# Reordering norm, router and output projection of a hybrid block, and halving the last tile

## The edit

The norm of a tile follows its own stream tile at once. The projection of a tile is cut so that the features of tile t - 1 are transposed three quarters through tile t, and its router follows at the end of tile t. The router takes the features as the stationary operand and the 16 columns of its weights as the moving one, and writes all tiles' logits side by side into one bank, so the logit copy and the eight transposes back go. The gatings of the heads lie elsewhere among the tiles. The last tile goes through VectorE's scale and add in two halves. The exponential's table is touched ahead of its use. The first expert's two halves of features have a bank each, and its first product waits for the first half alone.

```diff
--- before.py
+++ after.py
@@ -248,7 +248,6 @@
         wr = ot("wr", [P, KT, NE])
         aff = ot("aff", [P, NT // 2, 2, 32])
         eaff = ot("eaff", [P, NT, NE])
-        lgT = ot("lgT", [NE, NT, P])
         srt = ot("srt", [P, 2, NT])
         affT = ot("affT", [64, T // 2])
         topv = ot("topv", [64, CAP])
@@ -377,8 +376,6 @@
         h2_t = sem("h2_t")
         h2_c = sem("h2_c")
         rt_done = sem("rt_done")
-        lg_c = sem("lg_c")
-        lg_t = sem("lg_t")
         ex_arg = sem("ex_arg")
         ex_done = sem("ex_done")
         aff_ready = sem("aff_ready")
@@ -474,8 +471,12 @@
 
         def hbank(n):
 
-            return 4 + n % 2 if n < 4 else 6
-
+            return 4 + n % 2 if n < 4 else 4
+
+
+        def fbank(e, r):
+
+            return 6 if isinstance(e, int) and e == 0 and r == 1 else 7
 
         def col(kind, d, c0):
 
@@ -682,7 +683,7 @@
 
             for m in range(EC):
                 if m < ESLOT:
-                    sp.wait_ge(op_done, NT)
+                    sp.wait_ge(op_done, NT + 1)
                 else:
                     sp.wait_ge(lo_done, 2 * (m - ESLOT + 1))
                 load(0, m)
@@ -961,19 +962,18 @@
             gated_high(2)
             head_roots(1)
             head_scale(4)
+            gated_high(3)
+            head_scale(5)
 
             def feature_copy(t):
                 act.wait_ge(h2_t, t + 1)
                 if t >= 2:
                     act.wait_ge(rt_done, t - 1)
-                act.activation(h2T[:, t % 2], two(4, 6).rearrange("p (k t) -> p k t", k=KT),
+                act.activation(h2T[:, t % 2], two(6, 8).rearrange("p (k t) -> p k t", k=KT),
                                ACT.Copy).then_inc(h2_c, 1)
 
-            def logit_copy(t):
-                act.wait_ge(rt_done, t + 1)
-                act.activation(lgT[:, ORDER[t], :], ps[0:NE, 7, 0:P], ACT.Copy).then_inc(lg_c, 1)
-
-            for t in range(NT):
+            def stream_square(t):
+
                 act.wait_ge(x2_ready, t + 1)
                 act.dma_start(stream[ORDER[t] * P:(ORDER[t] + 1) * P, :], x2[t % 2][:]).then_inc(x2_out[t % 2], 16)
                 if t >= 1:
@@ -981,21 +981,31 @@
                 link(act.activation(h2[:, t % 2], x2[t % 2][:], ACT.Square, accum_out=stat[:, 0, t:t + 1]))
                 act.activation(stat[:, 1, t:t + 1], stat[:, 0, t:t + 1], ACT.Sqrt, bias=epsc[:],
                                scale=1.0 / D).then_inc(ss2_ready, 1)
+
+            def features_out(t):
+
+                act.wait_ge(h2_ready, t + 1)
+                act.dma_start(ffn_in[ORDER[t] * P:(ORDER[t] + 1) * P, :], h2[:, t % 2, :]).then_inc(h2_out[t % 2], 16)
+
+            for t in range(NT):
+                if t >= 4:
+                    feature_copy(t - 1)
+                stream_square(t)
+                if t < 2:
+                    head_scale(t + 6)
+                    gated_high(t + 4)
+                elif t == 2:
+                    feature_copy(0)
+                    feature_copy(1)
+                elif t == 3:
+                    feature_copy(2)
+                if 3 <= t < 5:
+                    gated_high(t + 3)
                 if t >= 1:
-                    act.wait_ge(h2_ready, t)
-                    act.dma_start(ffn_in[ORDER[t - 1] * P:(ORDER[t - 1] + 1) * P, :], h2[:, (t - 1) % 2, :]).then_inc(h2_out[(t - 1) % 2], 16)
-                    feature_copy(t - 1)
-                if t >= 2:
-                    logit_copy(t - 2)
-                if t + 5 < NT:
-                    head_scale(t + 5)
-                if t + 3 < NT:
-                    gated_high(t + 3)
-            act.wait_ge(h2_ready, NT)
-            act.dma_start(ffn_in[ORDER[NT - 1] * P:(ORDER[NT - 1] + 1) * P, :], h2[:, (NT - 1) % 2, :]).then_inc(h2_out[(NT - 1) % 2], 16)
-            logit_copy(NT - 2)
+                    features_out(t - 1)
+            act.activation(stat[:, 3, 0:1], epsc[:], ACT.Exp)
+            features_out(NT - 1)
             feature_copy(NT - 1)
-            logit_copy(NT - 1)
             act.wait_ge(ex_arg, 1)
             act.activation(eaff[:], eaff[:], ACT.Exp).then_inc(ex_done, 1)
 
@@ -1004,7 +1014,7 @@
 
                 act.wait_ge(xe_t, 2 * e + r + 1)
                 hk = KT // 2
-                act.activation(xeh[:, r * hk:(r + 1) * hk], ps[:, 7, :].rearrange("p (k t) -> p k t", k=hk),
+                act.activation(xeh[:, r * hk:(r + 1) * hk], ps[:, fbank(e, r), :].rearrange("p (k t) -> p k t", k=hk),
                                ACT.Copy).then_inc(xeh_done, 1)
 
             def split_high(e, m, first):
@@ -1326,9 +1336,7 @@
 
                 pe.wait_ge(hn_ready, n + 1)
                 if n >= 2:
-                    pe.wait_ge(ym_ready, min(n, 4) - 1 if n < 5 else n)
-                if n == 4:
-                    pe.wait_ge(op_free, 1)
+                    pe.wait_ge(ym_ready, n - 1 if n < 5 else n)
                 for h in range(H):
                     last = pe.transpose(ps[:, hbank(n), h * P:(h + 1) * P], hs[:, ORDER[n], h], ident[:])
                 last.then_inc(hn_t, 1)
@@ -1362,13 +1370,10 @@
                         last = out_product(t, n, k)
                 last.then_inc(op_done, 1)
 
-            def out_projection(t):
-                pe.wait_ge(ym_lo, t + 1)
-                pe.wait_ge(op_free, t - 1)
-                for n in range(2):
-                    for k in range(KT):
-                        last = out_product(t, n, k)
-                last.then_inc(op_done, 1)
+            def out_part(t, n, ks):
+                for k in ks:
+                    last = out_product(t, n, k)
+                return last
 
             pe.wait_ge(yg_lo, H)
             pe.wait_ge(state_up, NSU)
@@ -1381,8 +1386,8 @@
             head_turn(1)
             out_first(1, range(2, H))
             head_turn(2)
+            head_turn(3)
             out_rest(0)
-            head_turn(3)
             out_rest(1)
             head_turn(4)
             out_rest(2)
@@ -1393,9 +1398,9 @@
                 if t >= 1:
                     pe.wait_ge(h2_c, t)
                 else:
-                    pe.wait_ge(ym_ready, 4)
+                    pe.wait_ge(op_free, 1)
                 for k in range(KT):
-                    last = pe.transpose(ps[:, 4 + k // 4, k % 4 * P:(k % 4 + 1) * P],
+                    last = pe.transpose(ps[:, 6 + k // 4, k % 4 * P:(k % 4 + 1) * P],
                                         h2[:, t % 2, k * P:(k + 1) * P], ident[:])
                 last.then_inc(h2_t, 1)
 
@@ -1403,24 +1408,40 @@
                 pe.wait_ge(h2_c, t + 1)
                 if t == 0:
                     pe.wait_ge(op_in, 16 * 5)
-                if t >= 1:
-                    pe.wait_ge(lg_c, t)
+                    pe.wait_ge(ym_ready, 4)
                 for k in range(KT):
-                    last = mm(ps[0:NE, 7, 0:P], wr[:, k, :], h2T[:, t % 2, k], k == 0, k == KT - 1)
+                    last = mm(ps[:, 5, ORDER[t] * NE:(ORDER[t] + 1) * NE], h2T[:, t % 2, k], wr[:, k, :],
+                              k == 0, k == KT - 1)
                 last.then_inc(rt_done, 1)
 
-            for t in range(2, NT + 2):
-                if 3 <= t < NT:
-                    out_projection(t)
-                    if t + 3 < NT:
-                        head_turn(t + 3)
-                to_features(t - 2)
-                route(t - 2)
-
-            pe.wait_ge(lg_c, NT)
-            for n in range(NT):
-                last = pe.transpose(ps[:, 6, n * NE:(n + 1) * NE], lgT[:, n, :], ident[0:NE, 0:NE])
-            last.then_inc(lg_t, 1)
+
+            for t in range(3, NT):
+                pe.wait_ge(ym_lo, t + 1)
+                pe.wait_ge(op_free, t - 1)
+                half = out_part(t, 0, range(KT))
+                if t == NT - 1:
+                    half.then_inc(op_done, 1)
+                if t == 3:
+                    to_features(0)
+                out_part(t, 1, range(H))
+                if t == 3:
+                    route(0)
+                    to_features(1)
+                else:
+                    to_features(t - 1)
+                out_part(t, 1, range(H, KT)).then_inc(op_done, 1)
+                if t == 3:
+                    route(1)
+                    to_features(2)
+                    head_turn(6)
+                    route(2)
+                else:
+                    if t == 4:
+                        head_turn(7)
+                    route(t - 1)
+            to_features(NT - 1)
+            route(NT - 1)
+
             pe.wait_ge(aff_ready, 1)
             for n in range(NT // 2):
                 last = pe.transpose(ps[0:64, 0, n * P:(n + 1) * P], aff[:, n].rearrange("p a e -> p (a e)"), ident[:])
@@ -1433,19 +1454,20 @@
             def features(e, r):
 
                 pe.wait_ge(xe_in, e * 16 + 16)
-                if isinstance(e, int) and e == 0 and r == 0:
+                if isinstance(e, int) and e == 0:
                     pe.wait_ge(idx_ready, 1)
```

(65 more changed lines are left out.)

## The program it belongs to

```python
y = jnp.concatenate([y_g, o * h], axis=-1) @ w_out         # output projection
x = x + g * y
h2 = rms_norm(x, norm_ffn_g) * (1.0 + sc2) + sh2
aff = softmax(einsum('bnd,de->bne', h2, w_router))          # router
gate, idx = top_k(swapaxes(aff, 1, 2), capacity)            # 128 tokens per expert
xe = h2[idx]
ye = (silu(xe @ w_gate) * (xe @ w_up)) @ w_down * gate
x = x + g2 * scatter_add(idx, ye)
out = rms_norm(x, final_g)
```

## Where the time went without the edit

| | |
|---|---|
| median of three runs | 1795.7 us (1795.26 to 1799.47) |
| the profiled execution, and its span | 1796.74 us, 1794.9 us |
| TensorE, VectorE, ScalarE busy | 1671.7, 1348.8, 1043.0 us |
| mean granted TensorE clock | 0.972 |
| stream tile on VectorE: scale, add (128 x 1024) | 1.22, 1.23 us |
| square and root on ScalarE | 1.06 + 0.19, 0.29 us |
| norm on VectorE: two passes (128 x 1024) | 1.29, 1.23 us |
| eight feature transposes; the copy of the features | 0.89, 1.02 us |
| distance of two projection matmuls of 512 columns | 0.228 us |
| ranking the tokens (max, index, replace) | from 623.8 to 657.0 us |

### Profiler output for the unedited kernel

How to read it: one execution, slowest core, us unless ns; L and a number is a source line. 1 busy time by engine, 2 the same in 40 slices (tenths; PEclk the granted TensorE clock), 3 DMA queues, 4 the chain that set the end, 5 groups by cost and what they waited for, 6 DMA issues and landing times.

```text
span 1794.9 us, 21845 instructions
## 1 busy us (share of the span) xinstructions
PE 1671.7 (93%) x8224; PEld 1368.6 (76%) x8224; DVE 1348.8 (75%) x1305; ACT 1043.0 (58%) x960; POOL 146.4 (8%) x137
## 2 busy tenths in 40 slices
PE   5989999999889609999999999999999999999995
PEld 2579997888767508888888888888888888888884
DVE  2556543417854488889888898888898898899897
ACT  5253122236432307777777777777777777777775
POOL 3001100002100000101101101001011011011010
PEclk9899999999989859999999999999999999999998
DMA  9115631021222628999999999999999999999996
GB/s 340 55 33 158 194 106 48 24 70 48 85 82 100 251 83 325 359 390 383 369 398 372 372 395 371 380 390 369 381 390 368 384 387 369 388 387 366 389 378 243
DMA packets 204424, 492.81 MB, mean 275 GB/s; under 512 B 5700, under 2 KB 18792, under 8 KB 204376
## 3 DMA queue, kind: packets, MB, share of 16 engines
q1 hardware_dynamic: 188128, 436.35, 65.4%
q0 software_dynamic: 13248, 47.09, 8.7%
q10 hardware_dynamic: 3000, 8.70, 1.2%
HBM read 471.07 MB, written 21.05 MB: 274 GB/s over the span
## 4 chain that ended last, share of the span: by engine, by line
PE 87%; DVE 8%; ACT 2%; issue 1%; DMA 1%; ACTq 0%; DVEq 0%; POOL 0%; POOLq 0%
PE ps L1073 83%; PE ps L1479 2%; PE ps L1442 1%; DVE topi L1966 1%; DVE topv L1965 1%; DVE affT L1968 1%; DVE hs L1821 1%; DVE ring L2049 1%; PE ps L1091 0%; PE ps L1398 0%; ACT h2T L969 0%; DVE wl L2016 0%; ACT hs L909 0%; DVE bns L1839 0%; DVE wol L1873 0%
## 5 line engine op out<-in xcount | busy, mean ns | idle before, releaser
L2016 DVE TENSOR_TENSOR wl<-ring,wh 128x2048 fp32r<-128x2048 f32 x384 | 877.8, 2290 | 111.0 <-ACT wh L1017 110.8
L1017 ACT ACTIVATE wh<-ring 128x2048 fp32r<-128x2048 f32 x384 | 736.9, 1920 | 286.5 <-PE ps L1073 286.5
L1073 PE MATMUL ps<-wh,xel 128*128 128x512 f32 x1024 | 408.1, 398 | 1.4 <-DVE xel L1996 1.4
L1073 PE MATMUL ps<-wh,xeh 128*128 128x512 f32 x1024 | 401.6, 392 | 0.0
L1073 PE MATMUL ps<-wl,xeh 128*128 128x512 f32 x1024 | 400.9, 392 | 0.0
L1073 PEld LDWEIGHTS ps<-wh,xeh 128*128 128x128 f32 x1024 | 192.5, 188 | 45.0
L1073 PEld LDWEIGHTS ps<-wh,xel 128*128 128x128 f32 x1024 | 192.6, 188 | 42.7 <-DVE xel L1996 1.8
L1073 PEld LDWEIGHTS ps<-wl,xeh 128*128 128x128 f32 x1024 | 192.7, 188 | 41.1
L1073 PE MATMUL ps<-wh,hidl 128*128 128x512 f32 x512 | 204.0, 398 | 0.0
L1073 PE MATMUL ps<-wh,hidh 128*128 128x512 f32 x512 | 200.8, 392 | 0.0
L1073 PE MATMUL ps<-wl,hidh 128*128 128x512 f32 x512 | 200.3, 391 | 0.0
(11 more groups left out here) (367 smaller groups left out, 1997.6 us busy)
## 6 DMA issues: line engine op xcount, KB each, us to landing
ring<-in_w_gate_e SPq DMA_DIRECT2D x64, 2048.0 KB, 8.6
ring<-in_w_up_e SPq DMA_DIRECT2D x64, 2048.0 KB, 8.2
ring<-in_w_down_e SPq DMA_DIRECT2D x64, 2048.0 KB, 10.0
mbw<-in_w_mod POOLq DMA_DIRECT2D x32, 512.0 KB, 5.1
hpr<-in_w_in SPq DMA_DIRECT2D x12, 1024.0 KB, 5.4
moda<-in_w_mod SPq DMA_DIRECT2D x4, 2048.0 KB, 19.6
xs<-in_x POOLq DMA_DIRECT2D x8, 512.0 KB, 7.0
wor<-in_w_out SPq DMA_DIRECT2D x2, 2048.0 KB, 8.1
```

The source lines that it names most:

```text
L1017: act.activation(whv[m % 4], eview(m), ACT.Copy).then_inc(hi_done, 1)
L1073: return pe.matmul(o, l, r, start=start, stop=stop)
L2016: dve.tensor_tensor(wlv[m % 4], eview(m), whv[m % 4].bitcast(F32), ALU.subtract).then_inc(lo_done, 1)
```

## Measured

Change in run time: -0.33%.

The changed kernel takes 1791.86 us as the median of ten runs (1789.59 to 1793.84), the kernel before 1797.1 us in ten runs beside it. The ratio is 0.9967, 95% interval 0.9958 to 0.9976: faster by 0.33%, or 5.2 us, where 23 were forecast.

The account below looks back on a forecast made before the run. TensorE was taken to bound the kernel from 505 to 620 us, though not always fed. Terms of 6.5 + 7 + 6.7 + 2.6 = 23 us less gave 1773 us, range 1767 to 1781.

Parts of the forecast that it names:

- The projection: Stage up to the last tile's products: they should end near 589 us instead of 602.3, from terms of 6.5 and 7.
- the stand still: After the third tile TensorE stands still until VectorE has gated head 4; these 5.5 us should go.
- the cold clock: Router 0 plus the fourth tile take 15.48 us, where later ones take 13.23; most of it, 2.2 us, should go.
- the first copy wait: TensorE's first wait for a copy, around the third and fourth tile: 1 us should go.
- about 2 us back: Loss expected because router 2 must wait for ScalarE behind the fourth tile's square, leaving 6 to 7 us net.
- The later tiles: Four tiles: twelve matmuls cover the copy, 1.35 us each, and the narrow router costs about 0.5 less each; 7 us.
- From the last product to the softmax: Chain from the projection's last product to the softmax: 10.7 us instead of 17.4, so 6.7 less.
- The first expert: First expert's start, 5.18 us after its first transpose: separate banks and a start on half the features take 2.6 off.
- the ranking: Ranking of 40 us, said to be untouched by the change.
- The way to slower: VectorE's new order starves TensorE at third and fourth tile, narrow routers cost more through full weight loads: 1803 us; slower 0.02.

## Review

### Why the prediction was right about the side and wrong about the size

**The cause of the small gain.** The change made the kernel 0.33% faster, 5.2 us. With two further reorderings, of ScalarE's copies and of one norm on VectorE, the same change gives 17.8 us (1778.28 against 1796.04 beside it). So it lost the projection's share to the order of instructions, on ScalarE first (8.5 us of the stage) and then on VectorE (6.3). ScalarE squares tiles 2 and 3 ahead of the copies of features 0 and 2, which were ready to be copied: the transposes of tile 0 ended at 520.4 us and its copy began at 525.8, those of tile 2 at 538.3 and 541.8. Each square waits for VectorE, and VectorE for the load of a tile of x and the stores of normed tiles. TensorE waited 3.71 and 4.10 us for the two copies, and ran at half clock for some us behind each. With the copies put ahead of the squares and nothing else, the kernel took 1782.14 us in place of 1791.86, and the projection, from one and the same VectorE instruction ahead of it to its last product, 115.5 us in place of 124.0 (122.56 in the kernel before). With the norm of tile 1 ahead of the stream of tile 2 as well it took 1778.28 us, and the projection 109.2. The norm earlier without the copies left the ratio to the kernel before at 0.9967, where it was. The store of tile 1 earlier without the copies brought 2.9 us, with overlapping intervals, and 2.7 in the stage; copies and store together brought no more than the copies. The Trainium skill, in "PSUM — Partial Sum Buffer", section "Engine vs sequencer instructions", calls the queues of ScalarE and VectorE strictly first in, first out. By that rule a ready copy stays behind a square that waits, and the trace agrees: ScalarE stood idle for 6.21 and 8.19 us ahead of the two squares, and for the last 4.0 and 2.1 of them the copy behind was ready.

**The projection: the step that failed.** The forecast was 13.3 us less up to the last product (589 against 602.3). It had 6 to 7 us from the stand still, the cold clock and the first copy wait at the third and fourth tile, after "about 2 us back" for router 2 behind the fourth tile's square. The 5.5 us stand still did go. But the forecast saw one of the two late copies, priced it by half, took for granted that the scale of tile 2 and of tile 3 find their buffers free, and charged nothing for a cold clock behind a new wait. Measured: 1.4 us more, not 13.3 less. As the three tiles behind gave 1.7 us each, the third and fourth tile took about 6.5 us more, where 6 to 7 less were forecast (an estimate: 1.4 + 3 x 1.7). The norm of tile 1, which the change leaves behind the stream of tile 2, was no term of it either. Between the changed kernel and that with the copies and the norm of tile 1 both earlier lie 14.8 us of projection (124.0 - 109.2). Idle time accounts for 7.1 of them (3.71 + 4.10 - 0.68), and nearly all the rest is half clock: router 2 and the 36 products behind it took 14.58 us in the one and 10.37 in the other (4.2), and the stretch from the start of router 0 to the end of router 1, the same work without idle time, 10.4 and 7.1 (3.3). With both reorderings the stage is 13.4 us shorter than before. So a gain of the size forecast was to be had, but not with the orders on ScalarE and VectorE that the change has.

**The later tiles: right in sum, the router's part too large.** The forecast was that twelve products cover the copy (1.35 us a tile) and that the narrow router costs 0.5 us less, 1.85 together. The distance between the features of two such tiles was 15.46 us before and is 13.78 now, 1.7 less. The copy wait is gone whole. What is left beside it, 0.33 us, is less than the 0.5 forecast, and not all of it is the router's width. From the start of a router to the start of the next product it took 1.84 us before and 1.70 after (start, us; two rows of before, then two of after):
```profile
542.28 1.91 PE L1073 MATMUL ps<-h2T,wr 128*16 128x128 f32 x16 [1.35 <-ACT lgT L974]
544.12 0.50 PE L1073 MATMUL ps<-woh,ygTl 128*128 128x512 f32 x1
```
```profile
575.15 1.85 PE L1083 MATMUL ps<-wr,h2T 128*128 128x16 f32 x16
576.85 0.48 PE L1083 MATMUL ps<-woh,ygTl 128*128 128x512 f32 x1
```
The router of before started out of a wait. Where the narrow one does so as well, at full clock in the kernel with both reorderings, it took 1.81 us.

**From the last product to the softmax: mechanism right, two terms too small.** The forecast was 10.7 us in place of 17.4, so 6.7 less. Measured are 12.9 in place of 17.7, 4.9 less. Tile 6's norm, features and router, the logit copy and the transposes back did all leave the chain of this stretch. The forecast put the eight feature transposes at 1.1 us, near their 0.89 at full clock, and the router, which it called cold, at 2.5. TensorE stands idle for 4.5 us ahead of them and has a granted clock of 0.50 from 608 to 616 us. The transposes took 1.98 us and the router 3.61, together 2.0 more than forecast. The parts of the change that act here were not tried one by one. (The forecast's 40 us for the ranking are 33 by the table of before; no term of the sum rests on it.)

**The first expert: right at its start, partly given back.** The forecast was 2.6 us from two banks and a start on half the features. The first product did start 2.59 us sooner after the first transpose. But the first 72 products took 19.41 us in place of 18.29. Before, the products started 0.427 us apart, at half clock, up to 675.9 us, 8.6 us after the first transpose; in the changed kernel up to 671.5 us, 8.3 after it. The clock rose hardly sooner, so a product that starts sooner is mostly one more at half clock: 1.1 us back. In the traces of the five kernels in which copies, store or norm were reordered it rose 6.9 to 7.9 us after the first transpose, and only 0.4 to 0.9 us came back; why it varies is open. With this part alone in the kernel before, the trace had the same two numbers (2.59, and 19.43 for the 72 products), while the time, 1797.16 us against 1797.35, does not resolve the 1.5 us left. The forecast took nothing off for the clock here.

**The clock itself.** Two products of 512 columns start 0.427 us apart at a granted clock of 0.50, the 1.2 GHz level, and 0.228 at 1.00, the 2.4 GHz level. The Trainium skill, in "TensorE: Matmul & The Clock Gate", section "Wait — 56ns, not 53.3ns?", has 426.7 ns and 215.7 ns for the two. The slow figure agrees with this trace, and at the fast level the measured 0.228 us decides.

**The way to slower** was named as VectorE's order starving TensorE at the third and fourth tile, with dear narrow routers. The starving came true, by way of ScalarE's order more than VectorE's, and ate the stage's gain. It did not reach the other stretches, so the kernel stayed on the faster side. The narrow routers were not dearer.

### What to carry to other kernels

When a stage is reordered, follow each engine's own instruction list, not just the engine that bounds: a copy that TensorE waits for belongs ahead of an instruction that waits for something else. Where such a wait is mended, look for the next one: here it was a norm on VectorE. Price each new wait of TensorE with what comes after it, since here 7.1 us of idle time, with the half clock behind them, cost 14.6. And before an in-place buffer is needed a step sooner, check when its store and its reload are issued: a stage that was paced by its compute can turn out to be paced by the reload of a tile, or by a store that stands behind a waiting copy.

### What the runs showed of the hardware that was not expected

The half clock about doubles the price of small work. The eight transposes of a tile take 0.87 us at full clock and 1.98 at half, and the narrow router's 16 records 1.96 and 3.61. The narrow router saved little by its width. Here is the row of the narrow router's weight loads among the full-clock tiles of the changed kernel, from 558.3 to 602.8 us (busy, mean ns | idle before):
```profile
L1083 PEld LDWEIGHTS ps<-wr,h2T 128*128 128x128 f32 x51 | 6.2, 191 | 0.3
```
Its matmuls move 16 columns where they moved 128, an eighth, and the router as a whole, from its start to the start of the next product, took 1.70 us in place of 1.84, or 1.81 where it too started out of a wait. That the full 128 x 128 loads took over what the columns gave is likely, but was not tried by itself.

That a first product brought forward by 2.6 us does not keep all of them, as it starts at half clock, was also new. In the changed kernel and in the kernel before with this part alone 1.5 us were left, with 19.41 and 19.43 us for the first 72 products in place of 18.29, and in five others 1.6 to 2.2, with 18.71 to 19.23. For the kernel before there is one trace to set them against.
